# Layer 1's merge with tokens on the partitions: gate and branch products move 256 features

**Trace summary.** One profiled execution on the slowest core, in us unless ns is written; L12 is line 12 of the kernel. 1 busy time (PEld: TensorE's weight loads), 2 busy tenths in 40 slices (PEclk: granted clock), 3 DMA queues, 4 the chain that ended last, 5 costly groups with the idle time before them and its releaser, 6 DMA issues.

```text
span 1783.9 us, 23907 instructions
## 1 busy us (share of the span) xinstructions
PE 1611.7 (90%) x9908; PEld 950.3 (53%) x9908; DVE 640.7 (36%) x1203; ACT 345.1 (19%) x886; POOL 264.4 (15%) x295
## 2 busy tenths in 40 slices
PE   8999999999999999989899999999998677666787
PEld 4656577777785433324233587688975232232233
DVE  2765455677753112122020555363231110010101
ACT  3223445111132110100001422542220000000001
POOL 4202422344200000000000201235500000000000
PEclk9999999999999999999999999999999876796788
DMA  9525005254698999999999754436779999999996
GB/s 365 198 95 174 1 20 194 94 213 163 224 396 331 411 422 421 421 420 422 420 419 422 287 178 129 152 119 217 244 283 378 420 421 421 420 421 421 421 421 287
DMA packets 135186, 530.12 MB, mean 297 GB/s; under 512 B 10276, under 2 KB 72906, under 8 KB 80680
## 3 DMA queue, kind: packets, MB, share of 16 engines
q1 hardware_dynamic: 132204, 525.15, 74.8%
q0 software_dynamic: 2816, 3.45, 1.0%
q10 hardware_dynamic: 60, 0.02, 0.0%
HBM read 527.48 MB, written 1.09 MB: 296 GB/s over the span
## 4 chain that ended last, share of the span: by engine, by line
PE 65%; DMA 30%; DVE 3%; ACT 1%; issue 1%; SPq 0%; DVEq 0%; ACTq 0%
DMA ring<-in_w_e_dram 29%; PE ps L1475 14%; PE ps L1116 11%; PE ps L1761 11%; PE ps L1588 5%; PE ps L1534 4%; PE ps L1792 4%; PE ps L1008 3%; PE ps L1688 2%; PE ps L1406 2%; PE ps L1191 2%; PE ps L1316 2%; PE ps L1716 1%; PE ps L1428 1%; DMA ring<-in_w_mod_dram 1%
## 5 line engine op out<-in xcount | busy, mean ns | idle before, releaser
L1761 PE MATMUL ps<-ring,arena 128*32 128x256 f32 (+1 forms) x2784 | 364.6, 505 | 77.3 <-DMA ring<-in_w_e_dram 75.7
L1761 PEld LDWEIGHTS ps<-ring,arena 128*32 128x32 f32 (+1 forms) x2784 | 121.3, 128 | 298.6 <-issue 156.1
L1792 PE MATMUL ps<-ring,arena 128*32 128x256 f32 (+1 forms) x1456 | 201.5, 538 | 66.4 <-DMA ring<-in_w_e_dram 65.8
L1792 PEld LDWEIGHTS ps<-ring,arena 128*32 128x32 f32 (+1 forms) x1456 | 65.3, 135 | 196.0 <-issue 101.3
L2785 DVE COPY arena<-ps 32x512 f32<-32x512 f32 (+1 forms) x120 | 66.4, 553 | 255.1 <-PE ps L1792 253.9
L1851 ACT ACTIVATE arena<-ps 128x256 f32<-128x256 f32 (+4 forms) x227 | 97.3, 437 | 306.5 <-PE ps L1475 170.2
L2769 DVE TENSOR_TENSOR arena<-arena,ps 128x512 f32<-128x512 f32 (+1 forms) x32 | 17.7, 554 | 364.2 <-PE ps L1761 364.2
L2192 ACT ACTIVATE arena<-ps 128x512 f32<-128x512 f32 (+1 forms) x32 | 15.7, 490 | 671.2 <-PE ps L1761 671.2
L1475 PE MATMUL ps<-arena,ring 128*128 128x128 f32 (+1 forms) x728 | 127.7, 321 | 0.0
L1116 PE MATMUL ps<-arena,ring 128*128 128x512 f32 (+1 forms) x352 | 120.4, 497 | 0.0
L1475 PEld LDWEIGHTS ps<-arena,ring 128*128 128x128 f32 x728 | 109.5, 191 | 19.3 <-issue 11.5
(11 more groups left out here) (302 smaller groups left out, 1946.5 us busy)
## 6 DMA issues: line engine op xcount, KB each, us to landing
ring<-in_w_e_dram SPq DMA_DIRECT2D x354, 1024.0 KB, 15.3
ring<-in_w_in_dram SPq DMA_DIRECT2D x42, 1024.0 KB, 9.6
ring<-in_w_mod_dram SPq DMA_DIRECT2D x32, 1024.0 KB, 7.3
arena<-in_w_e_dram SPq DMA_DIRECT2D x20, 1024.0 KB, 7.1
ring<-in_w_mod_dram SPq DMA_DIRECT2D x16, 512.0 KB, 12.3
ring<-in_w_out_dram SPq DMA_DIRECT2D x8, 1024.0 KB, 10.1
arena<-in_w_mod_dram SPq DMA_DIRECT2D x8, 1024.0 KB, 13.9
arena<-in_w_br_ml_dram SPq DMA_DIRECT2D x8, 512.0 KB, 6.5
```

The costliest lines, as they stand in the source:

```text
L1761: mm = pe.matmul(ps[M * j:M * j + M, m, 0:NW], XSTs[l][e // GROUP % 2][:, kk, e % GROUP, 0:M], split_place[k][j // 2][:, j % 2 * NW:(j % 2 ...
L1792: mm = pe.matmul(ps[M * j:M * j + M, y_bank, 0:NW], hidTs[l][:, (kk % nb) * P + (kk // nb) * M:(kk % nb) * P + (kk // nb) * M + M], w[:, k ...
```

**Starting point.**

| what | value |
|---|---|
| time, median of 3 runs | 1783.75 us (1782.61 to 1785.49) |
| the profiled execution's own time, its span | 1785.7 us, 1783.9 us |
| busy share of the span: PE, PEld, DVE, ACT, POOL | 90%, 53%, 36%, 19%, 15% |
| chain that ended last: PE, DMA | 65%, 30% |
| DMA rate over the span, rate in the expert stages | 297 GB/s, about 421 GB/s |
| layer 1's gate products (L1475, 13 blocks of 28 calls) | 728 records of 128x128, in 1150 to 1293 us |
| layer 1's branch products (L1534, 64 calls) | 128 records of 128x256 |
| layer 1's output projection (L1588, 64 calls) | 128 records of 128x256, 1295.5 to 1323.9 us |

**Computes.**

```python
def merge(a, b, m, gates, w_br_mla, w_br_na, w_br_ml, w_out):
    g_a, g_b, g_m = jnp.split(jax.nn.sigmoid(gates), 3, axis=-1)
    flat = lambda t: t.reshape(t.shape[:2] + (-1,))
    y = g_a * (flat(a) @ w_br_mla) + g_b * (flat(b) @ w_br_na) + g_m * (m @ w_br_ml)
    return y @ w_out
...
    # gates = h @ w_in[:, 2736:5808], 3 x 1024 columns
    y, y_c = token_mixers(h, hc, ...)
    x = x + gt1 * rmsnorm(y, g_post1[l])
    h2 = rmsnorm(x, g_pre2[l]) * (1.0 + sc2) + sh2
    x = x + gt2 * rmsnorm(expert_choice_ffn(h2, w_router[l], w_e1[l], w_e3[l], w_e2[l]), g_post2[l])
```

**Modification.** In layer 1 the gate blocks 1 to 6 cover 512 features each (two loads of 256), and the tokens are the stationary operand: 128 tokens stand, 256 features move. Block 0 stays as it was. Three blocks (0 to 2) are worked off within attention, and blocks 3 to 6 in the merge. The branch products are turned in the same way, two token tiles by two feature blocks. ScalarE and VectorE work on tiles of 128 tokens x 512 features. The merged sum, now with tokens on the partitions, is turned back by 16 transposes on TensorE, eight for each half of the features, and copied out by ScalarE. The first half of the output projection of the first token tile (four of eight steps, four output blocks) is run ahead of the rest. Two expert loads that were issued within the merge (into `merged_end` and `yg`) are issued after it. Layer 0 keeps its form.

```diff
+EARLY, BLOCKS = (4, 3), (13, 7)
+def gate_loads(l, n):
+    if n == 0:
+        return [("in", l, C_MO + BLK, BLK)]
+    if l == 0:
+        return [("in", l, C_BG + (n - 1) % 3 * D + (n - 1) // 3 * BLK, BLK)]
+    half, m = divmod(n - 1, 3)
+    return [("in", l, C_BG + m * D + 2 * BLK * half + BLK * fh, BLK) for fh in range(2)]
...
+    if layer:
+        blocks = [gate_loads(layer, n) for n in range(1, BLOCKS[layer])]
+        branch = [("branch", layer, jp) for jp in range(KD // 2)]
+        for part in (blocks[0], blocks[1], branch[0:2], blocks[2], blocks[3], branch[2:4], blocks[4], blocks[5]):
+            loads += part
+        return loads + [("out", layer, nb) for nb in range(D // BLK)]
...
-SPARE_ORDER = [..., [14, 20, 23, 26], [32, 3, 41, 44]]
+SPARE_ORDER = [..., [14, 20, 23, 26, 17], [29, 32, 3, 41, 44]]
-    ahead("merged_end", "in", l, C_BG + D + 2 * BLK, BLK)
-    ahead("yg", "out", l, 2)
...
                 elif name == "merged_end":
-                    sp.wait_ge(sem("mg_sig"), before("mg_sig", l) + 2 * EARLY - 2)
-                    sp.wait_ge(sem("mlstm_out"), before("mlstm_out", l) + HEADS)
+                    sp.wait_ge(sem("merged_tr"), 4)
                 elif name == "yg" and l:
-                    sp.wait_ge(sem("mg_branch"), before("mg_branch", l) + 18)
+                    sp.wait_ge(sem("mg_branch"), before("mg_branch", l) + 12)
...
-                            sp.wait_ge(sem("mg_branch"), before("mg_branch", l) + 6 * (jp - 1))
+                            sp.wait_ge(sem("mg_branch"), before("mg_branch", l) + 6 * (jp // 2 if l else jp - 1))
...
-                    mm = pe.matmul(o, wt[:, k, :], at[:, k, :], start=name in first and k == 0, stop=k == 3,
+                    stationary, moving = (at, wt) if by_tokens(l, n) else (wt, at)
+                    mm = pe.matmul(o, stationary[:, k, :], moving[:, k, :], start=name in first and k == 0, stop=k == 3,
                                    skip_group_check=True)
...
+                def branch_by_tokens(n, c, freed=0):
+                    ...
+                    for fh in range(2):
+                        for k in range(nk_):
+                            mm = pe.matmul(ps[:, 3 + c, BLK * fh:BLK * fh + BLK], src[:, k, t * P:(t + 1) * P], branches[fh][:, k0 + k, :],
+                                           start=k == 0, stop=k == nk_ - 1, skip_group_check=True)
+                    ...
+                def turn_merged(half, c):
+                    pe.wait_ge(sem("merged"), before("merged", l) + 2 * half + c + 1)
+                    if half:
+                        pe.wait_ge(sem("merged_turned"), c + 1)
+                    for i in range(4):
+                        mm = transpose(ps[:, 6 + c, i * P:(i + 1) * P], merged_tokens[half][:, c, i * P:(i + 1) * P], P)
+                    mm.then_inc(sem("merged_tr"), 1)
+                def merge_by_tokens():
+                    for half in range(2):
+                        for n in range(3 * half + 1, 3 * half + 4):
+                            if n >= EARLY[l]:
+                                w = [next_slot() for _ in gate_loads(l, n)]
+                                for p in range(7):
+                                    for k in range(4):
+                                        gate_matmul(n, p, k, w)
+                                    if n == 4 and LATE_ORDER[p] == "P5":
+                                        turn_merged(0, 0)
+                                        pe.wait_ge(sem("mod_col"), 6)
+                                        turn_merged(0, 1)
+                            if n == 3 * half + 1:
+                                for fh in range(2):
+                                    pe.wait_ge(sem(f"branch_landed_{fh}"), 48 * (2 * l + half + 1))
+                            branch_by_tokens(n, 0, len(gate_loads(l, n)) if n >= EARLY[l] else 0)
+                            branch_by_tokens(n, 1)
+                            if n == 2:
+                                ...
+                                mod_turn(FIRST_GROUP[l])
...
+                def first_half_out():
+                    turn_merged(1, 0)
+                    pe.wait_ge(sem("merged_turned"), 2)
+                    ...
+                    for nb in range(D // BLK):
+                        for k in range(4):
+                            pe.matmul(ps[:, nb, 0:BLK], mergeds[l][:, k, 0:P], wo[nb][:, k, :], start=k == 0, stop=False, skip_group_check=True)
+                    turn_merged(1, 1)
...
+                        for k in range(4 if l and t == L.chunks[0] else 0, KD):
...
+                def turned_taken(half, c):
+                    act.wait_ge(sem("merged_tr"), 2 * half + c + 1)
+                    copy(mergeds[1][:, 4 * half:4 * half + 4, c * P:(c + 1) * P], ps[:, 6 + c, :].rearrange("p (k t) -> p k t", k=4))\
+                        .then_inc(sem("merged_turned"), 1)
...
+                def gated_by_tokens(n, c):
+                    half, m = divmod(n - 1, 3)
+                    g, dst, v = token_tiles[n][:, c, :], merged_tokens[half][:, c, :], 2 * (n - 1) + c + 1
+                    ...
+                    dve.tensor_tensor(g, g, ps[:, 3 + c, :], ALU.mult).then_inc(sem("mg_used"), 1)
+                    if m:
+                        ...
+                        ins = dve.tensor_tensor(dst, dst, g, ALU.add)
```

More of the change, by code:

```diff
@@ L239, with by_tokens, order_of, product_banks @@
 LATE_ORDER = ("P1", "P2", "P5", "P6", "P3", "P4", "P7")
-EARLY, BLOCKS = 4, 13
 L_TOKENS = (T, SEQ)
+def by_tokens(l, n):
+    return l == 1 and n > 0
 def gate_block(l, n):
[L246 to L252, removed]
+    return [BASE[l] + ring_loads(l).index(w) for w in gate_loads(l, n)]
+def order_of(l, n):
+    return EARLY_ORDER if n < EARLY[l] else LATE_ORDER
 def product_done(l, n, name):
-    return before("products", l) + 7 * n + 1 + order_of(n).index(name)
+    return before("products", l) + 7 * n + 1 + order_of(l, n).index(name)
 def added_before(l, n):
-    return before("gate_added", l) + (3 * n if n <= EARLY else 3 * EARLY + 4 * (n - EARLY))
+    return before("gate_added", l) + (3 * n if n <= EARLY[l] else 3 * EARLY[l] + 4 * (n - EARLY[l]))
 def copied_before(l, n):
-    return before("part_copied", l) + 4 * n + (2 if n >= EARLY else 0)
-def product_banks(n):
-    if n < EARLY:
+    return before("part_copied", l) + 4 * n + (2 if n >= EARLY[l] else 0)
+def product_banks(l, n):
+    if n < EARLY[l]:
         return ((6, 7, 7), (7, 6, 6))[n % 2]
     return n % 2, 2, 5
+def product_columns(l, n):
+    return slice(0, P if l and n == 0 else 2 * P)
+def quarter_at(l, n, tile, quarter):
+    th, fh = int(quarter[1]) - 1, int(quarter[2]) - 1
+    if by_tokens(l, n):
+        return tile[th][:, BLK * fh:BLK * fh + BLK]
+    half = L_TOKENS[l] // 2
+    return tile[fh][:, half * th:half * th + half]
 def early_products(l, i):
@@ L280, in early_products @@
     if l:
-        return 4 * max(2, 7 * EARLY * i // nu)
-    return max(8, 28 * EARLY * i // nu)
+        return 4 * max(2, 7 * EARLY[l] * i // nu)
+    return max(8, 28 * EARLY[l] * i // nu)
 def ended(l, i):
     first = early_products(l, i) if i else 0
-    return [divmod(p, 7) for p in range(7 * EARLY) if first <= 4 * p + 3 < early_products(l, i + 1)]
+    return [divmod(p, 7) for p in range(7 * EARLY[l]) if first <= 4 * p + 3 < early_products(l, i + 1)]
 def branch_bank(u):
@@ L491, in weight_sums_of, with gate_tile, quarters @@
             if l:
-                return [mT[:, :, 0:P], mT[:, :, P:2 * P], view(6144, 4, T)[:, :, 0:P]]
-            places = mixer_consts[:, 1152:1664], view(9728 if n < EARLY else 23056, 512), mod_tmp
+                wide = slice(0, 2 * P if n else P)
+                return [mT[:, :, wide], view(6144, 4, T)[:, :, wide], wuq_flat.rearrange("p (k n) -> p k n", k=4)[:, :, wide]]
+            places = mixer_consts[:, 1152:1664], view(9728 if n < EARLY[0] else 23056, 512), mod_tmp
             return [v.rearrange("p (k n) -> p k n", k=4) for v in places]
[L496 to L501, removed]
+        sg_m = [view(14336 + 512 * b, T) for b in range(4)]
+        token_tiles = {1: view(10240, 2, 512), 2: view(11264, 2, 512), 3: view(18432, 2, 512)}
+        token_tiles |= {4: token_tiles[2], 5: view(22016, 2, 512), 6: token_tiles[3]}
+        merged_tokens = token_tiles[1], token_tiles[4]
+        def gate_tile(l, n):
+            if by_tokens(l, n):
+                return [token_tiles[n][:, c, :] for c in range(2)]
+            if l:
+                return [view(9728 + SEQ * j, SEQ) for j in range(2)]
+            return early[2 * n:2 * n + 2] if n < EARLY[0] else [sg_m[(2 * n + j - 2) % 4] for j in range(2)]
+        def quarters(ws):
+            vs = [w.rearrange("p (k n) -> p k n", k=KD) for w in ws]
+            if len(vs) == 2:
+                return [vs[fh][:, 4 * kh:4 * kh + 4, :] for kh in range(2) for fh in range(2)]
+            return [vs[0][:, 4 * kh:4 * kh + 4, P * fh:P * fh + P] for kh in range(2) for fh in range(2)]
```

(125 more changed lines are left out.)

100 lines of the change are left out of this document (55 added, 45 removed).

**Predicted.** The prediction took TensorE to bound layer 1's merge, and weight loads the expert stage after it. Its terms, -2.3 + 2.4 - 2.5 us and some tenths saved between blocks, gave about -2.7 us: 1781 us, range 1776 to 1786.

**After the run.** About level: a run takes 0.23% more time than it did.

The changed kernel takes 1789.58 us (median of 15 runs, 1786.16 to 1790.90) against 1784.74 us before (15 runs, 1782.61 to 1787.93). The ratio is 1.0023, with a 95% interval from 1.0016 to 1.0030: slower by 4.1 us by this ratio, and by 4.8 us by the two medians. The profiled execution took 1790.23 us.

A forecast was written before the change was run, and what follows sets the result against it.

The forecast's parts named there:

- the new form hardly gains on TensorE: Gate records in blocks 1 to 12: 672 narrow ones take 74.9 us, 336 wide ones 72.6 us, gaining only 2.3 us.
- the transposes: Merge: 16 transposes leave 16 records or more, at 150 ns each, costing 2.4 us.
- the waits at the merge's ends: TensorE's waits for VectorE, 0.93 us at merge start and 1.20 us at its end, mostly covered; 2.5 us taken off.
- The sum: Whole change: -2.3 + 2.4 - 2.5 us and some tenths saved between blocks, about -2.7 us.
- no new wait comes in the merge: Layer 1's merge: only the idle time of before was counted, as a saving; no term for a new wait.
- one more block in attention costs there what it saves in the merge: One more block's worth of gate work moves into attention, lengthening it about as much as it shortens the merge.
- the two late expert loads fit: After the merge: 2 MB, about 5 us, fit idle DMA time ahead of the experts; otherwise 5 us returned, 1786 us.
- What the merge lost or gained reached the end: Merge to kernel end: what the merge gains should reach the end, as the queue has room before the expert stage.

**Why the prediction was wrong.**

The forecast was a gain of 2.7 us, to 1781 us, and at worst 1786 us. The kernel took 1789.6 us against 1784.7 us before.

The main cause of the outcome is one late weight load. In the changed kernel's merge the load queue stands at the second pair of branch weights until 1243.4 us, and the weights of gate block 5, one of the wide blocks worked off in the merge, wait behind them. They arrive at 1262.4 us, TensorE idles for 2.53 us, and then runs the block's 56 records in 14.01 us, not 12.09 us, at a granted clock of 0.61 in the first four microseconds. That is 2.5 + 1.9 = 4.4 us. With this load alone put ahead of the branch weights the kernel took 1785.3 us, against 1789.6 us with the change as it was made and 1784.5 us for the kernel before beside it. The second cause lies in attention, where GpSimd's longer sums hold up VectorE.

- **Right: the new form hardly gains on TensorE.** The prediction put a record of 256 columns at 216 ns against two of 128 columns at 111.5 ns each, which makes 2.3 us over the six wide blocks. The changed kernel's undisturbed blocks took 12.09 us for 56 records, 216 ns each.
- **Mis-sized, by little: the transposes.** They were put at 16 x 150 ns = 2.4 us. Eight took 0.87 us in the chain, so 16 cost about 1.7 us.
- **Right in kind, mis-sized: the waits at the merge's ends.** The sum took 2.5 us of idle time away. TensorE's waits for VectorE in the merge were 0.5, 0.9 and 1.2 us before, 2.6 us together; in the changed kernel 0.6 us at the start and 0.5 us at the end are left, so 1.5 us went.
- **The net gain came out where nothing new stood in its way, in part by luck.** With the load put ahead and GpSimd's sums cut in halves, merge and attention together took 139.3 us against 142.0 us before. That kernel took 1782.8 us against 1784.5 us, a ratio of 0.9991 (0.9982 to 1.0000), and its profile ended 2.6 us earlier, about the 2.7 us of the sum. But the waits gave 1.0 us less than the sum had and the transposes cost 0.7 us less, and these two errors nearly cancel.
- **Wrong: that no new wait comes in the merge.** The sum counted TensorE's records and took the idle time of before away, as if the weights would always be there. The diff changed both where the loads stand in the queue and what the queue waits for: the second pair of branch weights now waits for all branch products of the first half, and two gate blocks stand behind it. The row that gives a hint is DMA's share from 1217 to 1242 us, 0.73 before and 0.22 after: the queue stood still while loads that had room stood in it. This step lost 4.4 us.
- **Wrong: that one more block in attention costs there what it saves in the merge.** The gate work there was 30.4 us (one narrow block and two wide ones) in place of 25.0 us (four narrow ones), 5.4 us more. Attention grew by 8.1 us, from 54.5 to 62.6 us, so 2.7 us came on top. GpSimd's sums are nearly twice as long in the wide form (2.35 us for 1.27 us), and VectorE's scaling of the attention probabilities, 0.49 us where GpSimd is silent, took up to 2.55 us beside one, while transposes on TensorE waited for it. With the sums cut in halves attention took 60.2 us and the kernel 1786.2 us, and with most of those made in attention left out also 60.2 us and 1785.8 us, so the length of one sum is what mattered. The Trainium skill, page "SBUF — State Buffer", section "Who interferes with whom", says that VectorE in some forms, which a `tensor_scalar` can take, and GpSimd use a shared pair of ports, that the one that issues first holds it for a whole instruction, and that the other one blocks until then. The trace agrees in its timing: the six scalings of the changed kernel's attention that took longer than 0.49 us all began while a sum ran and ended 0.28 to 0.29 us after it. By the same section of the Trainium skill a VectorE `tensor_reduce` never contends on trn2, and the reduction here stays at 0.69 us with sums and without.
- **Right: that the two late expert loads fit.** They were named as the strongest way to a slower kernel, with 5 us. The experts took 441.3 us with them behind the merge and 441.4 us before. What the merge lost or gained reached the end almost unchanged in all kernels, as forecast: the range of the expert stage over them is 440.7 to 441.6 us.

The sum thus failed by two terms that it did not have: 4.4 us for block 5's weights and 2.7 us in attention, 7.1 us. The forecast of -2.7 us and these make +4.4 us; the spans differ by +4.6 us.

What stays open: how much the clock takes from the time in each execution. After a wait of 2.53 us block 5 lost 1.9 us at the lower clock; in the kernels with shorter sums it lost 0.4 us after a wait of 2.03 us and 0.2 us after one of 2.20 us, and the clock there shows 1.00. No run took the wait away and left the slow clock, so the split of the 4.4 us into 2.5 and 1.9 rests on one profile. The changed kernel's runs spread from 1786.2 to 1790.9 us, three of the 15 within 0.3 us of the lowest; whether these kept the full clock is not shown. The first wait of 1.2 us at attention's start, where the changed kernel has less gate work to fill in, was not tried by itself.

**What to carry to other kernels.**

When a change re-orders an in-order load queue, list for each load what it waits for and what stands behind it: a load that waits for late work holds back every load behind it, even those whose place has long been free. Sum the bytes from that release to the first use and set them against the time in between; here 5 MB had to come in the 16 us from 1243.4 us on, and took 19 us. When operations become fewer and longer on GpSimd, look at what VectorE does beside them, since one long sum can hold up a short scaling that is on the critical path, even where both engines are lightly used.

**What the runs showed of the hardware that was not expected.**

- A TensorE wait of 2.53 us was followed by a stretch of 4 us at a granted clock of 0.61, and the block in it took 14.01 us for 12.09 us. Waits of 2.03 and 2.20 us at the same place in two other kernels left the next four microseconds at 1.00, and the block took 12.45 and 12.32 us.
- A VectorE scaling of 128x512 took 0.49 us alone and 2.55 us beside a GpSimd sum of 2.34 us; beside sums of half the length the longest took 1.32 us in the kernel with the sums cut in halves and 1.59 us in the kernel before. It lost what was left of the sum when it started, less 0.2 us: one that began 2.26 us before the end of its sum lost 2.06 us, one that began 1.80 us before lost 1.60 us.
